# A Griffin-style encoder block on eight cores: the causal mask as two 64-row parts, and a reordered set-up

## The chip, the cores and the metric

The kernel runs on the 8 cores of one Trainium2 chip. Each core takes one of the 8 batch entries, and the cores exchange nothing. The metric is the device time of the slowest core in microseconds. Engines are named as in the profile: PE multiplies matrices (PEld is its loading of weights), ACT evaluates functions, DVE works elementwise, POOL does small steps and issues some DMAs, SP issues most DMAs. Each engine works through its own instructions in the order in which they are written.

## What is computed

The reference, cut to the parts that the change touches:

```python
def stick_breaking_attention(q, k, v):
    ...
    for start in range(0, s, Q_BLOCK):
        end = start + Q_BLOCK
        ...
        z = jnp.einsum('bhqd,bhkd->bhqk', qb, kb)
        t_idx = start + jnp.arange(Q_BLOCK)[:, None]
        s_idx = jnp.arange(end)[None, :]
        before = s_idx < t_idx
        log_keep = jnp.where(before, jax.nn.log_sigmoid(-z), 0.0)
        log_stick = lax.cumsum(log_keep, axis=3, reverse=True) - log_keep
        log_w = jax.nn.log_sigmoid(z) + log_stick
        w = jnp.where(before, jnp.exp(log_w), 0.0)
        outs.append(jnp.einsum('bhqk,bhkd->bhqd', w, vb))
    ...

def reference(x, norm_g, w_in, sgu_ln_g, sgu_ln_b, w_spatial, b_spatial, w_up_a, w_up_b, w_out, final_norm_g):
    ...
        h = rmsnorm(x, norm_g[l])
        proj = jnp.einsum('bsd,de->bse', h, w_in[l])
        q, k, v, z_a, u_b, v_b, z_b, g_a, g_b = jnp.split(proj, pts, axis=-1)
        y_a = stick_breaking_attention(...) * jax.nn.silu(z_a)
        y_b = spatial_gating(...) * jax.nn.silu(z_b)
        ...
        merged = jax.nn.sigmoid(g_a) * p_a + jax.nn.sigmoid(g_b) * p_b
        x = x + jnp.einsum('bsd,de->bse', merged, w_out[l])
    return rmsnorm(x, final_norm_g)
```

The sequence has 4096 positions of width 1024; there are 8 attention heads of 64, the weights of the spatial gating are masked in chunks of 64, and the roots are those of the RMS norm.

## The kernel before, in words

The sequence is cut into 32 blocks of 128 rows and 8 tiles of 512 rows. Two lists of steps, A_ORDER and B_ORDER, are worked through as "fills". A: for each block the mean square on ACT (`rms`, L906), its root on POOL (`pool_rs`, L1444), the normalised block on DVE (`hb`, L1121), its transposition on PE (`T`, L664), and for each tile t sixteen matmul groups `("mm", t, m)`: m 0 to 3 queries, 4 to 7 keys, 8 to 11 the gates of the attention branch (all L681), 12 to 15 values (L684), after each of which the differences of neighbouring values `dv` are made (L691, L693). B: the gating branch, the projections and the output. A fill goes into one of three PSUM banks; DVE or ACT empties it, and PE waits for a free bank.

The attention runs beside the fills. It has 32 chains, a tile of 512 queries and a pair of heads each; chains 0 to 3 belong to tile 0. A chain is made of units: `pe_z` writes the scores of 512 queries against 128 keys for both heads into one of two PSUM buffers `lp` (L787: two matmuls with 64 rows of contraction, one for each head, on the two halves of the array), ACT takes the sigmoid into a slot of a ring of 28 (L1010), DVE multiplies neighbouring slots (L1353), ACT takes a logarithm (L1020), PE sums logarithms (L801), ACT takes the exponential (L1026), DVE scales four slots (L1361), PE multiplies by the value differences (L819). Four units of each chain lie on the diagonal, 128 in all; there, two more matmuls (L791) with the identity as weights add a table of 0 and -30000 to the scores, one 128-row matmul of 512 columns for each head.

The order on each engine is written out: `PE_ORDER`, `ACT_ORDER`, `DVE_ORDER` and `SP_ORDER` say how many steps of which stream come next (on PE f for fills, a for scores and sums, o for outputs). POOL has its own sequence in `pool_main`: first the eight loads of the projection weights W1 (L1417), four roots, the multiply of the spatial weights by their mask (L1424), then the roots of the other blocks, and between these 37 pieces that rewrite the weights of B as bf16 in DRAM (`w_s`, L1448), beginning with block 8. SP issues the loads of x (L458), the constants, and the round trips through DRAM: normalised blocks `hT_s` (L499), queries `q_s` (stored L481, loaded L604), gates `za_s` (L488, L614), differences `dv_s` (L492, L626). An SP instruction that waits holds up all behind it. During the set-up the ring's slots 0 to 15 hold constants and slots 16 to 27 the first four blocks of x.

Of the kernel before, what the change touches and what calls it, by code (L numbers as in the profile page):

```python
# [22 lines left out]
def unpacked(text):  # L23
# [12 lines left out]
    "44f2a4f2a18f2a8f2a8f2a3f2a4f2a12f2a4f2a4f2a4f2a5f2a8f2a2faoa4f2a3fo2a3fo2a4fo2a4f2a4f2a4f2a5f2a8f2a"  # L36
    "2faoa4fo2a4f2o2a3f2a4f2a4f2a2f2a2f2a4f3aoao2ao2f2a3fo2a3f2a2f2a2f2a7f2a2f2a4f2o2a3fo2a3f2a3f2a3f2a4f"
    "4ao3f2af2o2a4f2a2f2a2f2a7f2a2f2a4f2o2a3fo2a3f2a3f2a2f2a3f2a4f4aoaoa2fo2a4f2a3f2af2a2f2a5f2a6f2a2f2a"
    "4f2o2a3f2o2a3f2a3f2a2f2a3f2a3f2a5f2a4fo2a2fo2aof2afof2a3f2a3f2af2a2fa2fa4f2a3f2a3f2o2aoao7a3f2a3f2af"
    "2a4f3o2a3fo2a3f2a3f2a4f4aofo2a3fo2a2f2a2f2a4f3a3f2o2a3f2a3f2afafa5f2a3f2a4fo2a3f2o4a2f2a6f2a2fao2a2f"  # L40
    "ao2a2f2a2fa4f2a2f2a2f2o2a2fo2a2f2a2f2a5f2afa3fo2a3fo2a3f2a3f2a5f4aof2o2a3f2a2f2a2f2a4f3a3f2o2a3f2a3f"
    "2afaf2afa5f2a3f2a4fo2a3f2o5afa3f2a4f2a2fao2a2fao2ao2a2f2a2fa4f2a2f2ao2ao4fo2a4f6a5f2afa6f2o2ao12f2a"
    "3f2a3f2a3f2a3f4ao5f2o2a3f2afafa3f2a3f2a5fa3f2a2foafa4f2o2a3f2a2f2a4f2a2f2a2f2a2o2f2a2fof2afafa3f2a2f"
# [43 lines left out]
def build_nc(S):  # L87
# [1323 lines left out]
    def pool_main(e):  # L1411
# [8 lines left out]
        for blk in range(4):  # L1420
            pool_rs(e, blk)
# [102 lines left out]
```

## Time and profile before

| | us |
|---|---|
| median of 3 runs (lowest, highest) | 1636.43 (1635.35, 1637.06) |
| the profiled execution | 1637.29 |
| its span, slowest core (core 7) | 1635.7 |
| spans of the eight cores | 1622.3 to 1635.7 |
| PE busy, share of the span | 1418.8, 87% |
| DVE busy | 1200.3, 73% |
| ACT busy | 1143.2, 70% |
| POOL busy | 157.9, 10% |

The page of the profile cuts the span in 40 slices and gives for each the busy tenths of the engines and the TensorE clock that was granted. It follows the chain that ended last back from the last instruction, and it groups instructions by line with the idle time before them and what ended it. The trace behind it answers by stretch of time, by line, by wait and in order of time. A busy share is an average over stages with different limits, so it is to be read by stretch.

### The profile page before, as it was taken

The page shows a single profiled execution, that of the slowest core. Times are in us where ns is not written, and L with a number is a line of the kernel's source. Part 1 is how long each engine was busy: PE and PEld are TensorE (multiplying, and loading weights), DVE is VectorE, ACT ScalarE, POOL GpSimd, SP SyncE. Part 2 cuts the span into 40 slices and gives each one's busy share as a digit, 9 for nine tenths or more (in the row PEclk, how much of TensorE's full clock was granted, in tenths as well). Part 3 has the DMA queues.
Part 4 walks back from the last instruction along what each step waited for, and adds up shares of the span by engine and source line. Part 5 has one row for each costly group of instructions (what it writes and reads, how often), then busy time and mean ns, then how long its engine had stood idle before and what let it go on. Part 6 is the DMA issues. An engine that isn't in the chain of part 4 may idle for free.

```text
span 1635.7 us, 26473 instructions; the slowest of 8 cores (1622.3 to 1635.7 us)
## 1 busy us (share of the span) xinstructions
PE 1418.8 (87%) x7287; PEld 564.4 (35%) x7287; DVE 1200.3 (73%) x1676; ACT 1143.2 (70%) x1420; POOL 157.9 (10%) x164
## 2 busy tenths in 40 slices
PE   2659998989899889889989888998998899899787
PEld 1324343334333333333333333333333333333233
DVE  2324566767669967886797698789779879878965
ACT  2224777878779777976895687688579668768951
POOL 2101111011001001100110010011011001101101
PEclk9779999989999999999999999999999999899998
DMA  9697776556634225333534334443354344336332
GB/s 189 183 151 140 160 160 135 122 102 139 131 100 171 85 97 196 135 96 109 198 120 124 137 133 162 148 181 104 108 204 155 107 153 152 117 125 226 142 135 91
DMA packets 123806, 229.87 MB, mean 141 GB/s; under 512 B 49808, under 2 KB 88080, under 8 KB 116496
## 3 DMA queue, kind: packets, MB, share of 16 engines
q1 hardware_dynamic: 80448, 195.66, 36.8%
q0 software_dynamic: 43216, 32.51, 12.4%
q8 instruction: 65, 1.06, 0.3%
q14 instruction: 77, 0.63, 0.1%
HBM read 202.05 MB, written 53.35 MB: 156 GB/s over the span
## 4 chain that ended last, share of the span: by engine, by line
PE 60%; ACT 12%; DVE 9%; issue 9%; DMA 8%; POOL 1%; DVEq 0%; ACTq 0%; SPq 0%; POOLq 0%
PE ps L726 11%; PE ps L681 8%; PE lp L787 8%; PE ps L819 7%; PE ps L759 6%; PE ps L749 5%; DVE ring L1361 4%; ACT ring L1010 4%; PE ps L719 4%; PE lp L791 3%; PE ps L684 3%; PE ps L713 2%; ACT L L1020 2%; DMA U<-x 2%; PE lp L801 2%
## 5 line engine op out<-in xcount | busy, mean ns | idle before, releaser
L1010 ACT ACTIVATE ring<-lp 128x1024 f16<-128x1024 f32 x576 | 563.4, 1028 | 191.1 <-PE lp L787 149.2
L1353 DVE TENSOR_TENSOR ring<-ring 128x1024 f16<-128x1024 f16 x500 | 341.9, 686 | 111.6 <-ACT ring L1010 104.2
L1361 DVE TENSOR_TENSOR ring<-ring,X 128x4096 f16<-128x4096 f16 x144 | 324.3, 2285 | 49.8 <-ACT X L1026 49.7
L726 PE MATMUL ps<-U 128*128 128x512 bf16 x1024 | 249.0, 390 | 7.1 <-DVE U L1095 4.0
L787 PE MATMUL lp<-q,kT 64*128 64x512 bf16 x1152 | 214.8, 414 | 30.3 <-ACT ring L1010 17.9
L681 PE MATMUL ps<-U 128*128 128x512 bf16 x768 | 183.4, 390 | 19.7 <-ACT kT L858 17.4
L819 PE MATMUL ps<-ring,dvb 128*64 128x512 f16 x1152 | 152.9, 396 | 32.1 <-DVE ring L1361 31.6
L726 PEld LDWEIGHTS ps<-U 128*128 128x128 bf16 x1024 | 96.5, 100 | 145.8 <-issue 48.1
L749 PE MATMUL ps<-U 128*128 128x512 bf16 x512 | 129.7, 395 | 8.9 <-DVE U L1276 4.7
L787 PEld LDWEIGHTS lp<-q,kT 64*128 64x128 bf16 x1152 | 68.1, 138 | 197.3 <-issue 195.7
L719 PE MATMUL ps<-U 128*128 128x512 bf16 x512 | 124.2, 388 | 4.9 <-ACT U L882 4.2
L759 PE MATMUL ps<-U 128*128 128x512 bf16 x512 | 120.0, 382 | 4.8 <-DMA U<-w_s 4.4
L681 PEld LDWEIGHTS ps<-U 128*128 128x128 bf16 x768 | 74.1, 100 | 115.1 <-issue 38.7
L801 PE MATMUL lp<-L,cstb 128*128 128x512 f16 x272 | 78.3, 412 | 38.2 <-ACT L L1020 37.6
L1246 DVE TENSOR_TENSOR U<-ps,U 128x512 f16<-128x512 f32 x116 | 77.5, 685 | 38.4 <-PE ps L749 33.7
L1438 POOL TENSOR_TENSOR st<-st,nh 128x1 f32<-128x1 f32 x32 | 27.9, 873 | 776.0 <-DVE st L1334 775.8
L819 PEld LDWEIGHTS ps<-ring,dvb 128*64 128x64 f16 x1152 | 60.0, 111 | 115.3 <-issue 83.4
L896 ACT ACTIVATE U<-ps 128x512 f16<-128x512 f32 x99 | 58.6, 601 | 58.3 <-PE ps L726 54.3
L1026 ACT ACTIVATE X<-lp 128x1024 f16<-128x1024 f32 x76 | 76.0, 1016 | 16.4 <-PE lp L801 15.9
L1020 ACT ACTIVATE L<-ring,tiny 128x1024 f16<-128x1024 f16 x76 | 84.4, 1142 | 1.3 <-DVE ring L1353 0.7
L791 PE MATMUL lp<-cstb 128*128 128x512 bf16 x256 | 78.9, 390 | 0.0
L1434 POOL TENSOR_TENSOR st<-st,nh 128x16 f32<-128x16 f32 x16 | 51.1, 3194 | 246.5 <-DVE st L1303 246.5
(102 smaller groups left out, 1501.6 us busy)
## 6 DMA issues: line engine op xcount, KB each, us to landing
U<-w_s SPq DMA_DIRECT2D x64, 768.0 KB, 4.8
U<-w_s SPq DMA_DIRECT2D x42, 1024.0 KB, 6.2
U<-x SPq DMA_DIRECT2D x60, 512.0 KB, 6.3
out<-U POOLq DMA_DIRECT2D x32, 512.0 KB, 3.5
hT_s<-U SPq DMA_DIRECT2D x8, 1024.0 KB, 8.0
U<-hT_s SPq DMA_DIRECT2D x8, 1024.0 KB, 8.1
dvb<-dv_s SPq DMA_DIRECT2D x20, 256.0 KB, 3.6
dvb<-dv_s SPq DMA_DIRECT2D x36, 128.0 KB, 3.5
```

The lines of the kernel that those rows point to most:

```text
L681: ins = e.matmul(ps, lhsT=W1[:, c, col:col + 128], rhs=hT1[t % 2][:, c, :], start=(c == 0), stop=(c == 7))
L719: ins = e.matmul(ps, lhsT=w[:, c, m * 128:(m + 1) * 128], rhs=hT3[:, c, :], start=(c == 0), stop=(c == 7))
L726: ins = e.matmul(ps, lhsT=w[:, o + c * 128:o + (c + 1) * 128], rhs=hT3[:, c, :], start=(c == 0), stop=(c == 7))
L749: ins = e.matmul(ps, lhsT=w[:, o + c * 128:o + (c + 1) * 128], rhs=(ya3 if kind == "pa" else gs3)[:, c, :], start=(c == 0), stop=(c == 3))
L759: ins = e.matmul(ps, lhsT=mT3[:, c, b * 128:(b + 1) * 128], rhs=w[:, c, :], start=(c == 0), stop=(c == 7))
L787: ins = e.matmul(ps[:, hh * 512:(hh + 1) * 512], lhsT=kT[HP[hh], p, base + i:base + 128 * G:G], rhs=qb[ch % 4][HP[hh], :], start=True, sto ...
L791: ins = e.matmul(ps[:, hh * 512:(hh + 1) * 512], lhsT=ident, rhs=NEGM[:, 3 - i:515 - i], start=False, stop=True)
L819: ins = e.matmul(OB[HP[hh], :], lhsT=dvb[b % 2][:, r0 + i, hh * 64:(hh + 1) * 64], rhs=ring[:, k % NRING, hh * 512:(hh + 1) * 512], start= ...
L1010: e.activation(out=ring[:, k % NRING, :], in_=ZP[TICK["z", k] % 2], func=AF.Sigmoid, scale=-0.125).then_inc(a_sig, 1)
L1020: e.activation(out=Lb[s % 3], in_=ring[:, kl % NRING, :], func=AF.Ln, bias=tiny).then_inc(a_ln, 1)
L1353: e.tensor_tensor(out=ring[:, k % NRING, :], in0=ring[:, (k - 1) % NRING, :], in1=ring[:, k % NRING, :], op=ALU.mult).then_inc(v_pr, 1)
L1361: e.tensor_tensor(out=ring[:, k:k + 4, :], in0=ring[:, k:k + 4, :], in1=Xb[s % 4].unsqueeze(1).to_broadcast([128, 4, 1024]), op=ALU.mult). ...
```

## The change

- The table of 0 and -30000 (NEGM) becomes STAIRS, 260 columns whose rows repeat after 64, and the identity becomes two weight matrices, UPPER and LOWER, which map those 64 rows on 128 keys. The columns of a diagonal unit are cut at 253 + i: below the cut with UPPER, above it with LOWER. For each part and head there is one matmul with 64 rows, in the order upper head 0, upper head 1, lower head 0, lower head 1, with the heads on the two halves of the array.
- POOL issues one weight load, then a root, two loads, a root, two loads, a root, two loads, a root, one load. The multiply of the spatial weights stands behind the root of block 7 instead of that of block 3, and the pieces of w_s begin with block 10.
- The constants come in two parts, the identity first. SP loads wsT, msk, lg and bsT after the last weight piece (`d_w1[5]`) and behind the x of block 7, ahead of the x of block 8; before, after the sixth piece to be issued (`d_w1[7]`) and ahead of the x of block 6. fg is loaded later.
- The queries and gates of tile 0 stay in the buffers of chains 0 to 3; their stores and loads fall away.
- Unit k uses ring slot (k + 16) mod 28. The sums over the spatial weights move from `("mm", 1, 0)` to `("mm", 1, 8)`, the bias made of them to `("mm", 2, 0)`.
- All four order tables are written anew.

```diff
 PE_ORDER = unpacked(
-    "44f2a4f2a18f2a8f2a8f2a3f2a4f2a12f2a4f2a4f2a4f2a5f2a8f2a2faoa4f2a3fo2a3fo2a4fo2a4f2a4f2a4f2a5f2a8f2a"
...
+    "43f2a2f2a21f2a7f2a9f2a3f2a2f2a4f2a14f2a4f2a4f2a5f2a8f2a2faoa4f2a4fo2a3f2a3fo2a4fo2a4f2a4f2a5f2a8f2a"
...
+    SLOT0 = 16
...
-    NEGM = cstb[:, 640:1155]
+    STAIRS = cstb[:, 640:900]
+    UPPER, LOWER = cstb[:, 900:1028], cstb[:, 1028:1156]
...
+    def slot(k):
+        return (k + SLOT0) % NRING
...
-        e.dma_start(out=c32, in_=cst_d).then_inc(d_cst, 16)
+        e.dma_start(out=c32[:, 0:128], in_=cst_d[:, 0:128]).then_inc(d_id, 16)
         yield 1
         sp_x1(e, 1)
         yield 1
         e.dma_start(out=g1, in_=g1_d).then_inc(d_g1, 16)
         yield 1
-        for blk in range(2, 6):
+        for blk in range(2, 4):
             sp_x1(e, blk)
             yield 1
-        e.wait_ge(d_w1[7], 16)
+        e.dma_start(out=c32[:, 128:NCST], in_=cst_d[:, 128:NCST]).then_inc(d_cst, 16)
+        yield 1
+        for blk in range(4, 6):
+            sp_x1(e, blk)
+            yield 1
+
+    def sp_setup2(e):
+        e.wait_ge(d_w1[5], 16)
...
+    def sp_setup3(e):
...
+            if kind == "hb" and a == 6:
+                yield from sp_setup2(e)
+            if kind == "mm" and a == 3 and m == 0:
+                yield from sp_setup3(e)
...
-            if kind == "mm" and m < 4:
+            if kind == "mm" and m < 4 and a > 0:
...
-            if kind == "mm" and 8 <= m < 12:
+            if kind == "mm" and 8 <= m < 12 and a > 0:
...
-                if h == 0:
+                if h == 0 and ch >= 4:
                     qt, p = chains[ch]
                     n = 4 * qt + p
-                    if ch >= 4:
-                        e.wait_ge(t_z, Q_UNITS[ch - 4])
-                    e.wait_ge(d_qs[n % 4], 16 * (n // 4 + 1))
+                    e.wait_ge(t_z, Q_UNITS[ch - 4])
+                    e.wait_ge(d_qs[n % 4], 16 * (n // 4))
...
-        for ch in range(NCH):
+        for ch in range(4, NCH):
...
-            if kind == "mm" and a == 1 and m == 0:
+            if kind == "mm" and a == 1 and m == 8:
...
-            for hh in range(2):
-                ins = e.matmul(ps[:, hh * 512:(hh + 1) * 512], lhsT=ident, rhs=NEGM[:, 3 - i:515 - i],
-                               start=False, stop=True)
+            cut = 253 + i
+            for part, lo, hi, o in ((UPPER, 0, cut, 3 - i), (LOWER, cut, 512, 0)):
+                for hh in range(2):
+                    ins = e.matmul(ps[:, hh * 512 + lo:hh * 512 + hi], lhsT=part[HP[hh], :],
+                                   rhs=STAIRS[HP[hh], o:o + hi - lo], start=False, stop=(hi == 512))
...
-        if k == 0:
-            e.wait_ge(v_cst, 1)
-            e.wait_ge(v_hb, 4)
+        if slot(k) == 0 and k < NRING:
+            e.wait_ge(v_cst, 2)
             e.wait_ge(g_wsb, 1)
             e.wait_ge(v_negb, 4)
+        if slot(k) == 8 and k < NRING:
+            e.wait_ge(v_hb, 4)
...
+            e.tensor_copy(out=qst[n % 4] if n >= 4 else qb[n], in_=bank(*x)).then_inc(v_f, 1)
...
-                e.tensor_tensor(out=zast[n % 4], in0=bank(*x), in1=zsig[n % 4], op=ALU.mult).then_inc(v_f, 1)
+                e.tensor_tensor(out=zast[n % 4] if n >= 4 else zab[n], in0=bank(*x), in1=zsig[n % 4], op=ALU.mult).then_inc(v_f, 1)
...
-        for j in (0, 1, 2, 3, 6, 7, 4, 5):
+        for n, j in enumerate((0, 1, 2, 3, 6, 7, 4, 5)):
             e.dma_start(out=W1[:, :, 256 * j:256 * (j + 1)],
                         in_=win_d[:, 256 * j:256 * (j + 1)].rearrange("(c p) n -> p c n", p=128)).then_inc(d_w1[j], 16)
-        e.wait_ge(g_nh, 1)
-        for blk in range(4):
-            pool_rs(e, blk)
-        e.wait_ge(d_ws, 16)
-        e.wait_ge(d_mk, 16)
-        e.tensor_tensor(out=wsT3.rearrange("p g t -> p (g t)"), in0=ws32, in1=mk32, op=ALU.mult).then_inc(g_wsb, 1)
+            if n == 0:
+                e.wait_ge(g_nh, 1)
+                pool_rs(e, 0)
+            if n in (2, 4, 6):
+                pool_rs(e, n // 2)
         n = 0
         for blk in range(4, NB):
             pool_rs(e, blk)
-            while n < NWC * (blk - 7) // (NB - 8):
+            if blk == 7:
+                e.wait_ge(d_ws, 16)
+                e.wait_ge(d_mk, 16)
+                e.tensor_tensor(out=wsT3.rearrange("p g t -> p (g t)"), in0=ws32, in1=mk32, op=ALU.mult).then_inc(g_wsb, 1)
+            while n < NWC * (blk - 9) // (NB - 10):
...
-    c[:, 640:1155] = np.where(4 * j >= cc - 3, NEG, 0.0)
+    cc = np.arange(260)[None, :]
+    c[:, 640:900] = np.where(4 * (j % 64) >= cc - 3, NEG, 0.0)
+    c[:, 900:1028] = np.where((j % 64 == s) | ((j % 64 == 63) & (s > 63)), 1.0, 0.0)
+    c[:, 1028:1156] = np.where(j % 64 == s - 64, 1.0, 0.0)
```

POOL, the start of its program, before (names are tiles, the arrow points from what is read; in brackets the semaphores an instruction waits for: v_ts is DVE's step ahead of a root, d_ws and d_mk the landing of the spatial weights and their mask):

```order
L1417 DMA U<-w_in 128x8x256 [waits d_x0_0,d_x0_1]
L1417 DMA U<-w_in 128x8x256 x7
L1444 TENSOR_TENSOR st<-st,nh 128x1 [waits g_nh,v_ts]
L1444 TENSOR_TENSOR st<-st,nh 128x1 [waits v_ts] x3
L1424 TENSOR_TENSOR wsb<-ring 128x1024 [waits d_ws,d_mk]
L1444 TENSOR_TENSOR st<-st,nh 128x1 [waits v_ts] x5
L1448 DMA w_s<-w_in 1024x1x512
```

POOL in the same place, after:

```order
L1461 DMA U<-w_in 128x8x256 [waits d_x0_0,d_x0_1]
L1491 TENSOR_TENSOR st<-st,nh 128x1 [waits g_nh,v_ts]
L1461 DMA U<-w_in 128x8x256 x2
L1491 TENSOR_TENSOR st<-st,nh 128x1 [waits v_ts]
L1461 DMA U<-w_in 128x8x256 x2
L1491 TENSOR_TENSOR st<-st,nh 128x1 [waits v_ts]
L1461 DMA U<-w_in 128x8x256 x2
L1491 TENSOR_TENSOR st<-st,nh 128x1 [waits v_ts]
L1461 DMA U<-w_in 128x8x256
L1491 TENSOR_TENSOR st<-st,nh 128x1 [waits v_ts] x4
L1474 TENSOR_TENSOR wsb<-ring 128x1024 [waits d_ws,d_mk]
L1491 TENSOR_TENSOR st<-st,nh 128x1 [waits v_ts] x3
```

The roots moved between the weight loads, and the multiply with its wait moved behind four more roots.

SP from the constants of the spatial gating on, before (v_hb is the normalised block that frees an x buffer, d_qs the landing of a query store):

```order
L440 DMA ring<-wsT 128x1024 [waits d_w1_7]
L442 DMA ring<-msk 128x1024
L444 DMA lgs<-lg 128x8
L446 DMA ring<-bsT 128x512
L448 DMA fgs<-fg 128x1024
L499 DMA hT_s<-U 128x4096 [waits a_f,v_f]
L481 DMA q_s<-U 128x512 [waits v_f]
L604 DMA q<-q_s 128x512 [waits d_qs_0]
L458 DMA U<-x 128x1024 [waits v_hb]
```

SP in the same place, after (rows that differ only in the tile's number are one row, with their count):

```order
L518 DMA hT_s<-U 128x4096 [waits a_f,v_f]
L473 DMA U<-x 128x1024 [waits v_hb] x2
L453 DMA ring<-wsT 128x1024 [waits d_w1_5]
L455 DMA ring<-msk 128x1024
L457 DMA lgs<-lg 128x8
L459 DMA ring<-bsT 128x512
L473 DMA U<-x 128x1024 [waits v_hb] x2
L511 DMA dv_s<-U 128x4x128 [waits a_f] x3
L518 DMA hT_s<-U 128x4096 [waits a_f,v_f]
```

The store of hT and the x of blocks 6 and 7 moved ahead of the constants, the query's store and load are gone, and the x of blocks 8 and 9 now stand right behind the constants and so behind the wait for the last weight piece.

PE at the first two units, before (lp0 and lp1 are the two score buffers; sizes are those of the output):

```order
L787 MATMUL lp0<-q0,kT 128x512 x2
L791 MATMUL lp0<-cstb 128x512 x2
L787 MATMUL lp1<-q0,kT 128x512 x2
L791 MATMUL lp1<-cstb 128x512 x2
L681 MATMUL ps5<-U 128x512 x8
```

PE at the first two units, after:

```order
L812 MATMUL lp0<-q0,kT 128x512 x2
L818 MATMUL lp0<-cstb 128x256 x4
L812 MATMUL lp1<-q0,kT 128x512 x2
L818 MATMUL lp1<-cstb 128x255 x2
L818 MATMUL lp1<-cstb 128x257 x2
L699 MATMUL ps5<-U 128x512 x8
```

Two matmuls of 512 columns became four of about 256; the units keep their place between the fills.

## Rows read from the trace of the kernel before

**Rows 1.** The page, part 4: the chain that ended last, by engine.

```profile
PE 60%; ACT 12%; DVE 9%; issue 9%; DMA 8%; POOL 1%; DVEq 0%; ACTq 0%; SPq 0%; POOLq 0%
```

**Rows 2.** Stretches: from:to us, length; busy us and count by engine; clock, DMA.

```profile
core 7: us, PE busy (x) PEld busy (x) DVE busy (x) ACT busy (x) POOL busy (x), PEclk, DMA share, GB/s
...
56.00:64.00 8.00, 8.00 (x31) 3.49 (x30) 1.28 (x1) 2.79 (x4) 0.45 (x1) 0.65 0.55 193
...
0.00:150.00 150.00, 85.10 (x405) 37.84 (x406) 42.48 (x66) 42.28 (x65) 24.61 (x35) 0.85 0.89 169
150.00:250.00 100.00, 95.65 (x521) 40.03 (x519) 63.34 (x87) 73.89 (x95) 16.59 (x23) 1.00 0.78 151
```

**Rows 3.** In order of time, 0 to 43 us: start, length, instruction, idle before.

```profile
11.42 7.19 POOL L1417 DMA_DIRECT2D U<-w_in  x8 [10.22 <-DMA ring<-x]
...
18.56 1.15 POOL L1444 TENSOR_TENSOR st<-st,nh 128x1 f32<-128x1 f32 x2
...
33.30 9.24 PE L681 MATMUL ps<-U 128*128 128x512 bf16 x32 [0.94 <-DVE U L1199]
```

**Rows 4.** In order of time, 43 to 83 us.

```profile
51.46 2.34 POOL L1424 TENSOR_TENSOR wsb<-ring 128x1024 bf16<-128x1024 f32 x1 [21.64 <-DMA ring<-msk]
...
55.84 1.01 PE L664 MATMUL ps<-cstb,U 128*128 128x128 bf16 x8 [13.29 <-DVE U L1121]
...
56.64 9.54 PE L681 MATMUL ps<-U 128*128 128x512 bf16 x32
...
66.47 7.07 PE L681 MATMUL ps<-U 128*128 128x512 bf16 x32
...
73.82 3.62 PE L684 MATMUL ps<-U 128*128 128x512 bf16 x16
...
82.69 0.41 PE L787 MATMUL lp<-q,kT 64*128 64x512 bf16 x2
```

**Rows 5.** The weight loads (L1417): us from issue to landing.

```profile
DMA to landing us min/median/max: 11.3/21.2/34.7
```

**Rows 6.** The chain in order of time, near 100 us: start, us, what.

```profile
94.50 24.32 DMA U<-x
```

**Rows 7.** Waits, 80 to 130 us: total, times, longest.

```profile
ACT U L906 <- DMA U<-x: 26.8, 3, 19.6
...
PE ps L681 <- ACT kT L858: 17.4, 1, 17.4
```

**Rows 8.** DMA issues of the whole span: count, KB each, us to landing.

```profile
w_s<-w_in POOLq DMA_DIRECT2D x3, 1024.0 KB, 25.8
...
ring<-msk SPq DMA_DIRECT2D x1, 512.0 KB, 9.9
```

**Rows 9.** Waits of SP's queue, 0 to 100 us.

```profile
SPq L603 <- DMA q_s<-U: 14.9, 2, 11.9
```

**Rows 10.** PE in order of time, 127 to 130 us: two diagonal units.

```profile
127.54 0.41 PE L787 MATMUL lp<-q,kT 64*128 64x512 bf16 x2
127.88 0.61 PE L791 MATMUL lp<-cstb 128*128 128x512 bf16 x2
128.42 0.41 PE L787 MATMUL lp<-q,kT 64*128 64x512 bf16 x2
128.76 0.61 PE L791 MATMUL lp<-cstb 128*128 128x512 bf16 x2
129.20 1.03 PE L681 MATMUL ps<-U 128*128 128x512 bf16 x4
```

**Rows 11.** In order of time near 614 us: two units off the diagonal.

```profile
614.04 0.21 PEld L787 LDWEIGHTS lp<-q,kT 64*128 64x128 bf16 x4 [0.41 <-issue]
614.05 0.66 PE L787 MATMUL lp<-q,kT 64*128 64x512 bf16 x4
...
614.64 0.82 PE L726 MATMUL ps<-U 128*128 128x512 bf16 x3
```

**Rows 12.** PE's waits of the whole span: total, times, longest.

```profile
PE lp L801 <- ACT L L1020: 37.6, 23, 4.9
```

**Rows 13.** The page, part 5: the group of Ln.

```profile
L1020 ACT ACTIVATE L<-ring,tiny 128x1024 f16<-128x1024 f16 x76 | 84.4, 1142 | 1.3 <-DVE ring L1353 0.7
```

More of the change, by code:

```diff
@@ L783, in pe_z @@
         if k == 0 or SBS[UNITS[k - 1][0]][0] != ch:
-            e.wait_ge(d_q[ch % 4], 16 * (ch // 4 + 1))
+            if ch >= 4:
+                e.wait_ge(d_q[ch % 4], 16 * (ch // 4))
+            else:
+                emptied(e, "mm", 0, p)
             emptied(e, "mm", qt, 4 + p)
+            if k == 0:
+                e.wait_ge(v_cst, 2)
         for hh in range(2):
@@ L819, in pe_o @@
                 ins = e.matmul(OB[HP[hh], :], lhsT=dvb[b % 2][:, r0 + i, hh * 64:(hh + 1) * 64],
-                               rhs=ring[:, k % NRING, hh * 512:(hh + 1) * 512], start=first, stop=(k == CH_END[ch]))
+                               rhs=ring[:, slot(k), hh * 512:(hh + 1) * 512], start=first, stop=(k == CH_END[ch]))
         ins.then_inc(t_o, 1)
@@ L1009, in act_sig @@
             e.wait_ge(t_o, (k - NRING) // 4 + 1)
-        e.activation(out=ring[:, k % NRING, :], in_=ZP[TICK["z", k] % 2], func=AF.Sigmoid,
+        e.activation(out=ring[:, slot(k), :], in_=ZP[TICK["z", k] % 2], func=AF.Sigmoid,
                      scale=-0.125).then_inc(a_sig, 1)
@@ L1019, in act_ln @@
             e.wait_ge(t_c, LAST_USE[s - 3] + 1)
-        e.activation(out=Lb[s % 3], in_=ring[:, kl % NRING, :], func=AF.Ln, bias=tiny).then_inc(a_ln, 1)
+        e.activation(out=Lb[s % 3], in_=ring[:, slot(kl), :], func=AF.Ln, bias=tiny).then_inc(a_ln, 1)
     def act_x(e, s):
@@ L1058, in dve_setup, with dve_consts @@
     def dve_setup(e):
+        e.wait_ge(d_id, 16)
+        e.tensor_copy(out=cstb[:, 0:128], in_=c32[:, 0:128]).then_inc(v_cst, 1)
+        yield 1
+    def dve_consts(e):
         e.wait_ge(d_cst, 16)
-        e.tensor_copy(out=cstb, in_=c32).then_inc(v_cst, 1)
+        e.tensor_copy(out=cstb[:, 128:NCST], in_=c32[:, 128:NCST]).then_inc(v_cst, 1)
         yield 1
@@ L1109, in dve_rest @@
             kind, a, m = x
-            if kind == "mm" and a == 1 and m == 0:
+            if kind == "mm" and a == 0 and m == 2:
+                yield from dve_consts(e)
+            if kind == "mm" and a == 2 and m == 0:
                 yield from dve_negb(e)
@@ L1126, in dve_rest @@
                 e.wait_ge(a_za, nth(*x))
-                e.tensor_tensor(out=zast[n % 4], in0=zsig[n % 4], in1=zsa, op=ALU.mult).then_inc(v_za, 1)
+                e.tensor_tensor(out=zast[n % 4] if n >= 4 else zab[n], in0=zsig[n % 4], in1=zsa, op=ALU.mult).then_inc(v_za, 1)
                 yield 1
@@ L1205, in dve_empty @@
             n = 4 * a + m
-            if n >= 4:
-                e.wait_ge(d_qs[n % 4], 16 * (n // 4))
-            e.tensor_copy(out=qst[n % 4], in_=bank(*x)).then_inc(v_f, 1)
+            if n >= 8:
+                e.wait_ge(d_qs[n % 4], 16 * (n // 4 - 1))
+            e.tensor_copy(out=qst[n % 4] if n >= 4 else qb[n], in_=bank(*x)).then_inc(v_f, 1)
         elif kind == "mm" and m < 8:
@@ L1352, in dve_pr @@
             e.wait_ge(v_pr, PR[k])
[L1353 removed]
+        e.tensor_tensor(out=ring[:, slot(k), :], in0=ring[:, slot(k - 1), :], in1=ring[:, slot(k), :],
                         op=ALU.mult).then_inc(v_pr, 1)
@@ L1366, in dve_y @@
         e.wait_ge(t_o, CH_END[ch] // 4 + 1)
-        e.wait_ge(d_za[ch % 4], 16 * (ch // 4 + 1))
+        if ch >= 4:
+            e.wait_ge(d_za[ch % 4], 16 * (ch // 4))
+        else:
+            emptied(e, "mm", 0, 8 + ch)
+            if ("mm", 0, 8 + ch) in EARLY:
+                e.wait_ge(v_za, nth("mm", 0, 8 + ch))
         emptied(e, "vl", qt, 0)
```

120 lines of the change are left out of this document (62 added, 58 removed).

## The prediction

> **What bounds the kernel now.** I read the shares of the engines first, then the stretches, then the set-up in order of time, then single matmuls. TensorE (PE) carries 60% of the chain that ended last [rows 1]. The stretches divide this: from 0 to 150 us PE is busy for 85.1 of 150 us, from 150 to 250 us for 95.65 of 100, with VectorE (DVE) at 63 and ScalarE (ACT) at 74 [rows 2]. So there are two targets. The first 150 us hold about 65 us of idle PE, put there by waits; after them a microsecond taken off PE's own work is mostly a microsecond off the end.
>
> In the first 150 us there are three holes. One: the first 512-column matmul starts at 33.30, since POOL issues all eight weight loads (7.19 us) before its first root at 18.56 [rows 3]. Two: 13.29 us before 55.84, where POOL stands in front of its multiply until the mask for the spatial weights has landed at 51.46, with the root of block 4 behind it [rows 4]. Three: 17.4 us near 120, put down to ACT's copies of the keys; ACT itself waited 19.6 us for one x load [rows 7], issued at 94.50 and 24.32 us under way [rows 6], while weight pieces of 1 MB, 25.8 us each [rows 8], were being rewritten in DRAM.
>
> **The change, part by part.** All sums go against the profiled execution, 1637.29 us (its span is 1635.7); the median of the runs is 1636.43, which is 0.9 less.
>
> *Roots between the weight loads.* The first root now follows one weight issue (0.90 us) instead of eight (7.19): 6.3 us earlier. The steps behind it (normalise, transpose, Square, three more roots, 14.7 us from 18.56 to 33.30) keep their order; the other roots wait for Squares further down this same chain, so the two issues now ahead of each are done by then. Gain 6.3. The first weights land 11.3 us after their issue [rows 5], at 22.7, before the new start at 27.0, so they don't take the gain back.
>
> *Root of block 4 ahead of the mask multiply.* The 13.29 us go, and so does what follows them: after that idle stretch the granted clock is 0.65 from 56 to 64 us [rows 2], between the levels of 1.2 and 2.4 GHz, and 32 matmuls take 9.54 us, the next 32 take 7.07 [rows 4]; 2.5 us more. Together 6.3 + 13.3 + 2.5 = 22.1 us for the first tile.
>
> *What is late next.* The first L684 group, at 73.82 [rows 4], would move to 51.7. It needs the last weight piece, issued near 17.7 (the eight issues end at 18.6 [rows 3]), which landed 34.7 us later [rows 5], at 52.4. So this wait is just touched: 0.7 us, or up to some 5 us, because the store of hT and two x loads now go out during the weight loads. Worse: SP now waits for that last piece before it issues wsT, msk, lg, bsT, and behind these the x of block 8. This x is issued near 55 and, if it takes as long as msk did, 9.9 us [rows 8], lands near 64. ACT's Square of block 8 waits for it, and behind it in ACT's queue stand the copies of dv that free the bank for the fourth L684 group, due near 57.5. I take 7 us for both waits together (2 to 13). Net for the first tile: 15 us (9 to 20).
>
> *First queries and gates kept on chip.* Eight stores and eight loads of 128 KB leave SP's queue. Those loads stood in front of x loads: SP waited 11.9 us for the first q_s store to land before it issued the first of these loads [rows 9]. That lay inside hole two; with the hole closed it would be the next thing late. Its own gain is 0, but the 15 us rest on it. The queries and gates go to their final buffers by the same DVE instructions.
>
> *Hole three.* The weight pieces start at block 10 instead of 8, so the x of blocks 8 to 11 meets none of them; ACT's Square of block 10 stands behind three key copies instead of ahead of all. Of the 17.4 us of wait [rows 7] and another slow pass like the 2.5 us above, 20 us, I take 17. The rest, or all of it, may come back one tile later, when the 1 MB pieces meet the hT store and the x of block 14: 0 to 20.
>
> *The mask.* Before, a diagonal unit is a pair of 64-row matmuls (they run beside one another) and two full 128-row matmuls of 512 columns. From start to start [rows 10]: pair to mask 0.34, mask to the next pair 0.54, mask to a full matmul 0.44. So a unit costs 0.88 us when another pair follows (63 of 128, counted in the order of PE), 0.78 when a full matmul does (65). After, the mask is two 64-row pairs of about 256 columns. No row shows such a pair. Two pairs of 512 columns in a row take 0.59 us, 614.05 to 614.64 [rows 11], one takes 0.34: the second adds 0.25. Spacing of full matmuls is 7.07/32, about 0.22 [rows 4], so half the columns take 0.11 off if the weight loads hide: 0.14; if they don't, the pair stays at 0.25. The four loads of two pairs are done in 0.21 us while the first pair runs [rows 11], 0.105 for a pair, which is nearer the low end: I take 0.16. A new unit is then 0.34 + 0.32 = 0.66 before a full matmul (gain 0.12), and 0.25 + 0.32 = 0.57 before another pair (gain 0.31). 65 x 0.12 + 63 x 0.31 = 27 us of PE; with 0.25 it is 4, with 0.14 it is 32. Of this I put three quarters on the path, since PE is the bound but the same waits for ACT and DVE stay: 20 us (3 to 32).
>
> A rule speaks against this. First the row: the loads of the second pair are finished at 614.25, within the first pair's matmuls and on the same rows of the array [rows 11]. The Trainium skill ("TensorE: Matmul & The Clock Gate", Part 3: Packing small matmuls) says that a weight load overlaps matmuls in flight only when its row group differs. By that rule the weights of the mask's lower part would wait for the matmuls of its upper part, and the sum would be that of rival (b); the row doesn't bear it out.
>
> *Order tables.* They are written anew throughout. In the places I read the steps keep their sequence nearly; I put 0 on it, -8 to +8. Ring slots beginning at 16 only let the first scores start before the set-up's constants are read: 0, since they come at 82.69 [rows 4] behind the first tile anyway, and move with it.
>
> **Sum.** 15 + 17 + 20 = 52 us: 1637.3 - 52 = 1585.3, and 0.9 less against the median: 1584.
>
> **Rivals.**
> (a) The x loads are late again, one tile on: hole three returns whole. For: the 1 MB pieces are only moved by two blocks. Against: they start further ahead of the hT store. 15 + 20 = 35: 1601.
> (b) The mask's pairs are bound by their weight loads, which wait for the pair before on the same rows: 0.25 each, so 15 + 17 + 3 = 35: 1601 too. Against it stand the four loads of rows 11.
> (c) Nothing is late: the last weights and the x of block 8 come in time, hole three closes whole, and all PE time saved counts: 20 + 20 + 32 = 72: 1564.
> (d) Slower: the new tables put each sum of logs (L801) so close behind its Ln (L1020) that PE stands at all of them. Now PE waits there 23 times, 37.6 us in all, 1.63 each [rows 12]; there are 76 Ln steps [rows 13]. The other 53 at the same price cost 86 us: 1584 + 86 = 1670. It decides from 52/1.63, that is 32 more such waits.
> (e) The gains are cancelled: the first tile's end stays where it was because the last weights, now sharing the DMA engines with 2 MB more, come 15 us later, hole three moves, and the mask gives 3: about 1634.
>
> **How the numbers follow.** Forecast 0.50, (a) 0.20, (b) 0.13, (c) 0.10, (d) 0.04, (e) 0.03. About 0.2%, 3 us, is what a measurement here can tell from no change. Forecast, (a), (b) and (c) are all faster: 0.93; (e) is the same: 0.03; (d) is slower: 0.04. The range: the best ends of all terms with the tables' 8 give 80 us, 1556, and the low end is put just above, at 1557; the high end is (a) with half the mask's gain, 15 + 10 = 25 us, 1612. Left out are (d), (e), (a) and (b) coming together (15 + 3: 1618) and part of (a) alone.
>
> **What will show it.** First 512-column matmul near 27 us (right) or after 32 (wrong); no PE gap over 3 us before 50 us, and one of 4 to 8 us near 57 to 65 that ACT's Square of block 8 ends; the first scores near 68 instead of 82.69; no wait of ACT for x over 6 us near 85 to 130. Start to start, a pair of 256 columns at 0.14 to 0.18 us; the mask's line some 20 to 30 us less PE time together with its switches. I am wrong if the first scores come after 75 us, if a unit before a full matmul still takes 0.78 us, or if PE's gaps after 150 us, where it is now idle for about a tenth, grow by more than the mask gives.

## The result and the profile after

The changed kernel takes 1568.91 us (median of four runs, 1565.72 to 1573.66) beside 1636.68 for the kernel before: a ratio of 0.959, 95% interval 0.956 to 0.962, or 68 us less. The forecast was 1584, 52 us less. The profiled run took 1565.72 us; its slowest core, core 3, has a span of 1563.7. Some executions are some per cent longer than the others of the same kernel, with a lower granted clock on some of the cores; the ratios, and the runs called compared, leave these out.

Lines of the kernel after are shifted: L681 is L699 now, L684 L702, the differences of the values L711 (L691 before), the scores L812, the mask L818, the sums of logs L828, their Ln L1052, ACT's Square L937.

The page of after, part 4, the chain by engine:

```profile
PE 51%; DMA 14%; DVE 11%; ACT 11%; issue 11%; SPq 1%; DVEq 1%; POOL 0%; ACTq 0%; POOLq 0%
```

PE's share fell from 60%, DMA's rose from 8 [rows 1]. The stretches of after (busy us and count by engine, clock, DMA share, GB/s):

```profile
0.00:150.00 150.00, 105.77 (x587) 49.11 (x587) 55.77 (x87) 58.87 (x86) 26.70 (x38) 0.92 0.92 175
150.00:250.00 100.00, 93.73 (x576) 40.51 (x575) 68.43 (x90) 77.08 (x97) 17.09 (x21) 0.98 0.93 161
```

In the first 150 us PE works 20.7 us more than before [rows 2]. PE of after in order of time (start, length, instruction, idle before):

```profile
24.56 8.66 PE L699 MATMUL ps<-U 128*128 128x512 bf16 x32 [0.94 <-DVE U L1238]
...
40.83 5.30 PE L699 MATMUL ps<-U 128*128 128x512 bf16 x16 [3.71 <-DMA U<-w_in]
...
46.41 7.07 PE L699 MATMUL ps<-U 128*128 128x512 bf16 x32
...
66.41 0.58 PE L711 MATMUL ps<-U,cstb 128*128 128x512 bf16 x1 [5.71 <-DVE U L1261]
...
67.22 3.62 PE L702 MATMUL ps<-U 128*128 128x512 bf16 x8
...
72.36 0.41 PE L812 MATMUL lp<-q,kT 64*128 64x512 bf16 x2
72.61 0.38 PE L818 MATMUL lp<-cstb 64*128 64x256 bf16 x4
72.83 0.38 PE L812 MATMUL lp<-q,kT 64*128 64x512 bf16 x2
73.04 0.38 PE L818 MATMUL lp<-cstb 64*128 64x255 bf16 x4
73.38 0.81 PE L699 MATMUL ps<-U 128*128 128x512 bf16 x3
...
124.19 0.58 PE L711 MATMUL ps<-U,cstb 128*128 128x512 bf16 x1 [8.32 <-ACT U L895]
```

The first 512-column matmul starts at 24.56 instead of 33.30 [rows 3]. The 13.29 us gap [rows 4] is gone; in its place stand 3.71 us for the fourth weight piece and 5.71 that lead back to ACT's Square of block 8, by way of DVE's queue (ACT, then DVE, in order of time):

```profile
64.11 1.06 ACT L937 ACTIVATE U<-U 128x1024 bf16<-128x1024 f32 x1 [8.72 <-DMA U<-x]
...
65.36 0.15 DVE L1153 TENSOR_SCALAR st<-st 128x1 f32<-128x1 f32 x1 [7.54 <-ACT U L937]
65.47 0.69 DVE L1261 CAST U<-ps 128x512 bf16<-128x512 f32 x1
```

Behind both waits PE works at a lower granted clock, 0.66 and 0.50 (stretches: busy us, clock, DMA):

```profile
41.00:46.00 5.00, 5.00 (x17) 1.89 (x16) 0.00 (x0) 0.60 (x1) 0.00 (x0) 0.66 1.28 154
66.00:72.00 6.00, 5.59 (x17) 2.27 (x18) 2.73 (x4) 0.60 (x1) 0.21 (x1) 0.50 0.20 46
```

The first scores come at 72.36 instead of 82.69. A diagonal unit takes 0.47 us from its scores to the next scores (72.36 to 72.83) and 0.55 to a full matmul (72.83 to 73.38); it was 0.88 and 0.78 [rows 10]. The 17.4 us near 120 [rows 7] are gone, and 8.32 us near 124 have come. The waits of the whole span (total, times, longest):

```profile
PE ps L711 <- ACT U L895: 21.9, 4, 8.3
PE lp L828 <- ACT L L1052: 21.3, 19, 2.0
...
ACT U L895 <- DMA dv_s<-U: 23.3, 4, 8.9
```

ACT's copies of dv (L895), and PE behind them, now wait for a store of dv that has not landed. The waits of the sums of logs for Ln fell from 37.6 to 21.3 us, the longest from 4.9 to 2.0 [rows 12].

PE's matmuls, the mask left out, stand in nearly the same sequence in all kernels here, 7031 of them. So the start of the one that has n of them ahead of it tells how far each kernel is ahead of the one before, in us (medians over the six cores of each profiled run whose trace has them all):

| kernel, n = | 32 | 192 | 320 | 448 | 1000 | 2000 | 4000 | last |
|---|---|---|---|---|---|---|---|---|
| before, at | 33 | 81 | 124 | 159 | 271 | 491 | 947 | 1617 |
| after | 8 | 8 | 27 | 24 | 28 | 36 | 57 | 73 |
| mask alone | 0 | -1 | -1 | 0 | 1 | 7 | 13 | 16 |
| set-up on old tables | 8 | 15 | 29 | 22 | 22 | 21 | 24 | 28 |
| set-up and mask on old tables | 8 | 14 | 31 | 23 | 23 | 28 | 35 | 37 |
| set-up and new tables, old mask | 8 | 9 | 26 | 23 | 24 | 26 | 35 | 40 |
| pieces from block 8 | 8 | 9 | 13 | 22 | 25 | 32 | 53 | 69 |
| the version that beats both | 8 | 19 | 37 | 39 | 31 | 50 | 69 | 88 |

The first 160 us give 24 us. The other 49 of after come bit by bit from there to the end.

### The profile page after: what moved, and what is told of

The parts are those of the page before. It is cut to its first block, busy times and chain, and to the rows that moved or that the text cites. A ratio compares the mean times of both kernels' runs of the same rounds, so it can differ in the third digit from the quotient of the medians.

```text
span 1563.7 us, 26955 instructions; the slowest of 8 cores (1549.3 to 1563.7 us)
## 1 busy us (share of the span) xinstructions
PE 1363.5 (87%) x7543; PEld 562.8 (36%) x7543; DVE 1197.8 (77%) x1677; ACT 1142.3 (73%) x1420; POOL 167.9 (11%) x164
## 4 chain that ended last, share of the span: by engine, by line
PE 51%; DMA 14%; DVE 11%; ACT 11%; issue 11%; SPq 1%; DVEq 1%; POOL 0%; ACTq 0%; POOLq 0%
PE ps L746 12%; PE lp L812 7%; PE ps L846 6%; PE ps L769 5%; PE ps L699 5%; DVE ring L1400 5%; PE ps L779 4%; DMA U<-x 4%; ACT ring L1042 4%; PE ps L739 3%; DMA dv_s<-U 3%; PE lp L828 2%; DMA y_s<-za 2%; DMA U<-w_in 2%; ACT L L1052 2%
## 5 line engine op out<-in xcount | busy, mean ns | idle before, releaser
L812 PE MATMUL lp<-q,kT 64*128 64x512 bf16 x1152 | 213.6, 415 | 30.7 <-ACT ring L1042 23.4
L699 PE MATMUL ps<-U 128*128 128x512 bf16 x768 | 185.0, 392 | 11.2 <-DMA U<-w_in 3.7
L746 PEld LDWEIGHTS ps<-U 128*128 128x128 bf16 x1024 | 94.5, 99 | 147.2 <-issue 49.3
L812 PEld LDWEIGHTS lp<-q,kT 64*128 64x128 bf16 x1152 | 67.7, 138 | 169.1 <-issue 166.5
L699 PEld LDWEIGHTS ps<-U 128*128 128x128 bf16 x768 | 72.2, 100 | 106.2 <-issue 34.4
L828 PE MATMUL lp<-L,cstb 128*128 128x512 f16 x272 | 74.2, 396 | 21.7 <-ACT L L1052 21.3
L1052 ACT ACTIVATE L<-ring,tiny 128x1024 f16<-128x1024 f16 x76 | 84.4, 1142 | 1.8 <-DVE ring L1392 1.3
L769 PEld LDWEIGHTS ps<-U 128*128 128x128 bf16 x512 | 46.6, 99 | 81.8 <-issue 34.8
L779 PEld LDWEIGHTS ps<-U 128*128 128x128 bf16 x512 | 47.9, 99 | 72.8 <-issue 21.4
```

Of the source, the lines that this page charges most:

```text
L699: ins = e.matmul(ps, lhsT=W1[:, c, col:col + 128], rhs=hT1[t % 2][:, c, :], start=(c == 0), stop=(c == 7))
L746: ins = e.matmul(ps, lhsT=w[:, o + c * 128:o + (c + 1) * 128], rhs=hT3[:, c, :], start=(c == 0), stop=(c == 7))
L769: ins = e.matmul(ps, lhsT=w[:, o + c * 128:o + (c + 1) * 128], rhs=(ya3 if kind == "pa" else gs3)[:, c, :], start=(c == 0), stop=(c == 3))
L779: ins = e.matmul(ps, lhsT=mT3[:, c, b * 128:(b + 1) * 128], rhs=w[:, c, :], start=(c == 0), stop=(c == 7))
L812: ins = e.matmul(ps[:, hh * 512:(hh + 1) * 512], lhsT=kT[HP[hh], p, base + i:base + 128 * G:G], rhs=qb[ch % 4][HP[hh], :], start=True, sto ...
L828: ins = e.matmul(ps[:, hh * 512:(hh + 1) * 512], lhsT=nLater if j == s else nOnes, rhs=Lb[j % 3][:, hh * 512:(hh + 1) * 512], start=(j == ...
```

## The experiments

My theory after the comparison: PE's own time for the diagonal units fell by 63 x 0.41 + 65 x 0.23 = 41 us, not by 27, and nearly all of it is on the path; the set-up gives the rest. Rivals: the forecast's sizes (20 and 32), and a gain that PE's waits take back.

**The mask alone.** The kernel before with its tables and set-up, and

```diff
-            for hh in range(2):
-                ins = e.matmul(..., lhsT=ident, rhs=NEGM[:, 3 - i:515 - i], ...)
+            for part, lo, hi, o in ((UPPER, 0, cut, 3 - i), (LOWER, cut, 512, 0)):
+                for hh in range(2):
+                    ins = e.matmul(..., lhsT=part[HP[hh], :], rhs=STAIRS[HP[hh], o:o + hi - lo], ...)
```

> The kernel before with its own order tables and its own set-up; only the mask is in 64-row parts. Theory: the units of a diagonal cost PE 0.878 and 0.784 us before and 0.461 and 0.532 after, 43 us over the 128 units, and nearly all of it lies on the path, so about 1594 us (1588 to 1602). Rival, the forecast's own term: 27 us of PE of which three quarters count, 1617. Second rival: PE's waits for ACT and DVE take the gain back and the 68 us come from the set-up, 1622 or more.

Measured: 0.986 (0.978 to 0.994), the compared runs from 1614.9 to 1625.4, some 20 us less than before. The theory falls: the units are as short as in after (medians 0.46 and 0.53 us), yet only about half of what they save arrives. The time lies near the rivals, 1617 and 1622, and can't tell these apart.

**The set-up and the tables, with the old mask.** The diff above, the other way round, in the kernel after.

> The kernel after with its order tables and its set-up, but the mask as before, two full matmuls of 512 columns. Theory: the set-up is worth the 29 us by which step 450 to 700 of PE comes earlier in the trace of after, so 1608 us (1600 to 1613), first scores near 72 us. Rival, the forecast's split: set-up 32, so 1605, which this run can hardly tell from the theory. Second rival, the set-up gives most of the 68 us: 1590 or less.

Measured: 0.970 (0.961 to 0.980), runs of 1593.8 to 1595.9. Neither theory nor forecast: this half gives some 45 us, 32 at the least. The start times show why: 23 us have come by the 448th matmul, another 17 come later, where the set-up is long over. The order tables are what is left; a run of their own follows below.

**No mask at all**, and **the mask's four matmuls in another sequence**:

```diff
-            for part, lo, hi, o in ((UPPER, 0, cut, 3 - i), (LOWER, cut, 512, 0)):
-                for hh in range(2):
+            for hh in range(2):
+                for part, lo, hi, o in ((UPPER, 0, cut, 3 - i), (LOWER, cut, 512, 0)):
```

> The kernel after with the mask left out: the future positions aren't taken out of the scores, so the output is another. It prices what is left of the mask. Theory: PE is still the bound, and a unit without mask would be about 0.20 us shorter on either kind (0.461 to 0.25, 0.532 to 0.34), 26 us over 128 units: 1543 us (1540 to 1552). Rival: ACT and DVE hold the path by now, and the rest of the mask is free: 1563 or more.

> The kernel after with the four matmuls of the mask in another sequence: both parts of the first head, then both of the second, so that neighbours use the same 64 rows of the array. Theory: the halves of the array work side by side only when the next matmul is on the other half; the mask then takes three times 0.11 us instead of two, 0.11 x 128 = 14 us more, 1583. Rival one: four short matmuls are paced by their issue at 54 ns each whatever rows they use: 1569, no change. Rival two: on the same rows each load of weights waits for the matmul before it as well, 0.2 us and more per unit: 1595 or later.

No mask: 0.949 (0.942 to 0.956), the compared runs between 1553 and 1567. That is about 10 us less than after by the times and 16 by the ratios, where PE would save 26. Both named times missed; what is left of the mask counts in part, as the mask's saving did, but the interval is too wide to say for how much.

Other sequence: 0.950 (0.943 to 0.958). It isn't slower. PE of that kernel in order of time:

```profile
73.76 0.41 PE L812 MATMUL lp<-q,kT 64*128 64x512 bf16 x2
74.00 0.38 PE L818 MATMUL lp<-cstb 64*128 64x256 bf16 x4
74.22 0.38 PE L812 MATMUL lp<-q,kT 64*128 64x512 bf16 x2
```

Four matmuls of some 256 columns take 0.22 us, as in after. Rival one holds: which half of the array the neighbour uses makes no difference here. The Trainium skill ("TensorE: Matmul & The Clock Gate", Part 3: Packing small matmuls) lets a load of weights overlap matmuls in flight only on another row group. Here the trace disagrees with that rule, as [rows 11] did: in this sequence every second matmul and its load follow one on the same rows, and the four still take 0.22 us. Its compared runs lie some 8 us below those of after in the middle, but in another set of runs and with a wide interval; I don't claim a gain.

**The tables.** The kernel after with the order tables of before on all engines (steps that only one kernel has are put in or taken out), once with the new mask, once with the old one.

```diff
-PE_ORDER = unpacked("43f2a2f2a21f2a7f2a9f2a3f...")
+PE_ORDER = unpacked("44f2a4f2a18f2a8f2a8f2a3f...")
...
```

> The kernel after, unchanged, as the base of the other kernels of this call. Both theories: the same ratio to the kernel before as the first time, 0.959 with an interval of 0.956 to 0.962.

> The kernel after, its set-up and its mask, but with the order tables of before on all four engines (steps that only one of the two kernels has are put in or taken out where they belong). The new mask on the old tables gave about 20 us, on the new tables about 30 beside the old mask, and in the trace PE's wait for Ln ahead of the sums of logs fell from 37.6 to 21.3 us. Theory: the new tables hold the rest, about 13 us: 13 us slower than after in the same call (8 to 20), with the waits of the sums for Ln back at 33 to 40 us. Rival, the forecast's term: the tables are worth nothing, within 4 us of after.

> The set-up of after alone: old mask and the order tables of before (steps that only one of the two kernels has are put in or taken out). Theory: the set-up alone gives the 22 to 25 us by which steps 700 to 1250 of PE came earlier with the old tables, 1612 to 1616 beside 1638, a ratio of 0.984 to 0.987. Rival, the forecast's terms: 15 and 17, that is 32, 1606, a ratio of 0.980. Second rival: the set-up's gain is mostly the new tables' and it gives 10 us or less, 0.994 or more.

Measured: after again 0.961 (0.958 to 0.964); old tables with the new mask 0.978 (0.977 to 0.980), with the old mask 0.987 (0.985 to 0.989), as the theory for that run said. So the tables are worth 29 us (1637.9 x 0.0177) in one and the same set of runs, twice what the theory said and far from the forecast's zero. PE's waits for Ln in the kernel on old tables are back:

```profile
PE lp L828 <- ACT L L1052: 38.4, 23, 4.9
```

and behind a long one PE is slow as well (in order of time):

```profile
931.45 1.90 PE L739 MATMUL ps<-U 128*128 128x512 bf16 x8
937.41 2.72 PE L828 MATMUL lp<-L,cstb 128*128 128x512 f16 x6 [4.06 <-ACT L L1052]
939.92 3.53 PE L739 MATMUL ps<-U 128*128 128x512 bf16 x8
```

The same eight matmuls take 1.90 us ahead of the wait and 3.53 after it, and the granted clock there is 0.50, the lower of its two levels (stretch: busy us, clock, DMA):

```profile
937.00:943.00 6.00, 5.59 (x14) 1.96 (x14) 4.18 (x6) 5.90 (x8) 2.93 (x1) 0.50 0.00 0
```

The four kernels side by side, from their pages (us of the slowest core):

| set-up of after, with | span | PE busy | PE not busy | sums wait for Ln |
|---|---|---|---|---|
| old tables, old mask | 1612.8 | 1423.2 | 189.6 | 37.1 |
| old tables, new mask | 1597.3 | 1386.1 | 211.2 | 38.4 |
| new tables, old mask | 1594.0 | 1411.0 | 183.0 | 20.2 |
| new tables, new mask (after) | 1563.7 | 1363.5 | 200.2 | 21.3 |

Down a pair, the mask takes 37 or 48 us off PE, of which 22 or 17 come back as time in which PE waits: 15 us of span on the old tables, 30 on the new ones. Across, the tables take 12 or 23 us off PE's busy time and 7 or 11 off its idle time. The 17 us less wait for Ln are the one large item that shows among the waits in both pairs, and part of it comes back as other waits. I have not tried that item without the rest of the tables, nor one engine's table alone.

Each row of this table is one core of one execution, so the splits are rough. By the medians over the six cores whose trace has all matmuls, the mask takes 29 or 43 us off PE and 20 or 11 come back; the tables take 5 or 19 off PE's busy time and 6 or 15 off its idle time. The clock may have a part in it: over the compared runs and all cores the mean granted clock is 0.963 in the set-up on old tables and 0.958 with the mask added, and on the new tables 0.963 and 0.962 (0.959 in after again). How much of the gain that took is not shown.

**Roots last.** In the kernel after, POOL's first four roots behind all eight weight issues again:

```diff
-            if n == 0:
-                pool_rs(e, 0)
-            if n in (2, 4, 6):
-                pool_rs(e, n // 2)
+        for blk in range(4):
+            pool_rs(e, blk)
```

> The kernel after with one part undone: POOL issues all eight weight loads before its first four roots. Theory, the forecast's term: the first 512-column matmul comes 6.3 us later (30.9 instead of 24.6) and the end with it, 1577 (+4 to +9 beside after). Rival: the first tile ends by what lands last (the fourth weight piece near 40.7, the last near 55.0, the x of block 8 near 64), so first scores stay within 2 us of 72.4 and the time within 3 us of after.

Measured: 0.956 (0.954 to 0.959), no slower than after. PE of that kernel in order of time:

```profile
30.67 1.87 PE L699 MATMUL ps<-U 128*128 128x512 bf16 x4 [0.94 <-DVE U L1238]
...
48.18 7.07 PE L699 MATMUL ps<-U 128*128 128x512 bf16 x32
...
73.55 0.41 PE L812 MATMUL lp<-q,kT 64*128 64x512 bf16 x2
```

The first 512-column matmul is 6.1 us later, the 46.41 group 1.8, the first scores 1.2. The rival holds: in the first tile, what lands last sets the end. The 6.3 us of this step are worth nothing on the path of this kernel.

**Pieces from block 8.**

```diff
-            while n < NWC * (blk - 9) // (NB - 10):
+            while n < NWC * (blk - 7) // (NB - 8):
```

> The kernel after with one part undone: the pieces of the weight rewrite start at block 8 again. Theory, the forecast's term: the wait for x near 85 to 115 is back (ACT over 10 us for one x), 10 to 17 us slower than after. Rival: the pile of 1 MB pieces costs as much wherever it stands, only one tile earlier, and the wait of 8.3 us near 124 goes in exchange: within 4 us of after.

Measured: 0.959 (0.957 to 0.962), the same as after. PE of that kernel, in order of time, then ACT's waits from 70 to 130 us:

```profile
84.15 5.30 PE L699 MATMUL ps<-U 128*128 128x512 bf16 x16 [4.07 <-ACT U L895]
...
108.03 7.17 PE L699 MATMUL ps<-U 128*128 128x512 bf16 x24 [7.61 <-ACT kT L889]
```

```profile
ACT U L937 <- DMA U<-x: 10.5, 1, 10.5
```

The x wait is back, as the theory said, and the wait near 124 is gone, as the rival said; the start times are 15 us behind after at the 320th matmul and 2 at the 448th. The rival decides: the postponed start moves the wait by one tile and gains nothing.

**Four buffers for the stores of dv.**

```diff
+    dvst += [fg[:, 256 * i:256 * (i + 1)].bitcast(F16).rearrange(...) for i in range(2)]
...
-                e.activation(out=dvst[a % 2], ...
+                e.activation(out=dvst[a % 4], ...
```

> The kernel after with four buffers instead of two for the stores of dv during the first pass (the two new ones lie in the place of the final gain, which is loaded after that pass). In the trace of after PE waits 21.9 us in four places for ACT's copies of dv, and ACT 23.3 us in four places for the landing of the store two steps before. Theory: the buffers are what it lacks; the gaps of 8.3 us near 124, 7.0 near 288 and 5.2 near 393 go and it is 10 to 18 us faster than after. Rival: the DMA engines are the bound there (93% busy from 150 to 250 us), and the next landing, of x or of the load of dv, stops the same engines: within 4 us of after.

Measured: 0.956 (0.952 to 0.960), 4 us less than after beside it, with intervals that overlap. The waits for dv stores are gone, and this stands in their place (PE in order of time, then ACT's waits from 70 to 260 us):

```profile
151.13 2.29 PE L701 MATMUL ps<-U 128*128 128x512 bf16 x5 [10.49 <-ACT kT L891]
```

```profile
ACT U L939 <- DMA U<-x: 32.1, 5, 13.0
```

In after ACT waited 19.0 us for x in that stretch. By the slowest core the rival holds, and the landing that is next takes over. The mean span of all eight cores over the compared runs fell more, from 1559.3 to 1551.6 us, so the buffers give something, though less than the 10 to 18 named.

**The x of block 8 first, and four dv buffers.**

```diff
-            if kind == "hb" and a == 6:
-                yield from sp_setup2(e)
             if kind == "hb" and 4 <= a and a + 2 < NB:
                 sp_x1(e, a + 2)
+            if kind == "hb" and a == 6:
+                yield from sp_setup2(e)
...
-            if blk == 7:
+            if blk == 8:
                 e.wait_ge(d_ws, 16)
...
```

> As dv4, and in the first tile the x of block 8 is issued ahead of the four loads of wsT, msk, lg and bsT, POOL's multiply by the mask stands behind the root of block 8, and the first store of hT goes out behind the x of block 9. Theory: the 5.7 us gap before 66 us, the slow pass behind it (about 2.5) and the 3.7 us gap before 41 go as well: first scores at 62 to 66 us instead of 72, and 6 to 10 us faster than dv4. Rival: the first scores come earlier, but the waits for x, dv and weights of the second tile take it back: within 3 us of dv4.

Measured: 0.949 (0.947 to 0.950), the compared runs from 1550.2 to 1553.7, 18 us less than after in the same set. It beats both kernels, and the one with four buffers alone by 14 us, more than the 6 to 10 named. The first store of hT also goes out later in it, behind the x of block 9, so these steps are tried together. PE in order of time:

```profile
53.05 5.08 PE L704 MATMUL ps<-U 128*128 128x512 bf16 x15 [3.14 <-DMA U<-w_in]
...
63.05 0.41 PE L814 MATMUL lp<-q,kT 64*128 64x512 bf16 x2
...
142.12 3.41 PE L701 MATMUL ps<-U 128*128 128x512 bf16 x8 [9.76 <-ACT kT L891]
```

The first scores come at 63.05, 9.3 us earlier than in after. The wait before 142 us is the next x, for which ACT stood 12.29 us.

**The weight pieces spread by bytes**, on top of that: small pieces first, the five of 1 MB over blocks 14 to 31.

```diff
-            while n < NWC * (blk - 9) // (NB - 10):
-                pool_wc(e, n)
+            while n < NWC and sum(KBS[i] for i in WC_ORDER[:n + 1]) <= sum(KBS) * (blk - 9) // (NB - 10):
+                pool_wc(e, WC_ORDER[n])
```

> As combo, and the pieces of the weight rewrite go out by bytes instead of by number: the small ones first, the five of 1 MB spread over blocks 14 to 31, with the same first and last block. In the trace of combo ACT waits 12.3 us for the x that lands at 140.2, while four pieces of 1 MB or half of it, issued from 83.7 to 103.2, land only at 102.7 to 141.4, and PE waits 9.8 us at 142. Theory: that pile is the cause; the 9.8 us gap and a slow pass of 2.5 us go, 8 to 14 us faster than combo: ratio to before 0.940 to 0.944. Rival: the wait only moves to the tile where the big pieces go now, within 3 us of combo, 0.947 to 0.951.

Measured: 0.959 (0.954 to 0.963), slower than without it; neither theory. The stretches of its slowest core, core 1 (busy us, clock, DMA share), and under them those of the same core without the spreading:

```profile
0.00:150.00 150.00, 123.71 (x651) 55.66 (x652) 63.94 (x97) 66.96 (x97) 29.72 (x42) 0.88 0.97 175
150.00:300.00 150.00, 128.74 (x707) 53.00 (x705) 93.25 (x117) 104.27 (x127) 20.35 (x26) 0.87 0.85 129
```

```profile
0.00:150.00 150.00, 108.52 (x628) 50.73 (x629) 61.52 (x94) 63.02 (x93) 28.93 (x41) 0.94 0.99 182
150.00:300.00 150.00, 135.49 (x817) 58.40 (x815) 105.71 (x131) 118.33 (x144) 24.70 (x29) 0.98 0.76 145
```

PE is busy 15 us more in the first 150, but at a granted clock of 0.88 instead of 0.94, and then loses more at 0.87 from 150 to 300. On core 3 of the same run the clock was 0.99 in the first stretch; against the same core without the spreading it was 19 us ahead at its 640th matmul (the mask counted) and had nothing left at the 1600th. From 150 to 300 us its clock was 0.91 instead of 0.95, and PE was busy 122.54 us instead of 132.32, so waits took part of it as well. Why the clock was lower, and which wait held core 3, stays open.

## Why the prediction was right and wrong

The sign and the range held, and the forecast was 15 us too high, by errors that partly cancel. Term by term:

- *Roots between weight loads* (6.3): the first matmul moved by 8.7, not 6.3, since the x for which POOL's first weight load waits lands earlier as well (8.14 instead of 10.77 us; only 128 of the constants' columns are now loaded ahead of it). On the path it is worth nothing (roots last).
- *Root of block 4 ahead of the mask multiply* (15.8): the gap went, and the 32 matmuls at 46.41 take 7.07.
- *What is late next* (7): 5.71 us behind the Square of block 8, at the place and of the size that was named, though the last link was DVE's cast of the values, in DVE's queue behind its step for block 8, and not ACT's copies of dv. But also 3.71 at 40.83, where I had said that no gap over 3 us would come before 50: the fourth weight piece, issued at 12.71, landed at 40.69. First scores 10 us earlier, not 15. What the sum left out is the slow pass behind each new wait, though it had counted one in hole two: 16 matmuls take 5.30 us at 40.83 instead of 3.62, and the way from 66.41 to the first scores takes 5.95 where the same matmuls took 3.13 in the kernel before (79.22 to 82.35). These 4.5 us, and 3.6 us more of waiting than the 7 (3.71, 5.71, and 1.21 for the last weight piece), outweigh the 2.4 us by which the first matmul came earlier than I had said. Issuing that x first, with the mask multiply and the first store of hT moved back, took a further 9 us off.
- *Hole three* (17): in its place 8.3 us one tile later. The set-up on old tables is 29 us ahead at the 320th matmul and 22 at the 448th, so 7 us are handed back there. ACT's longest wait for x from 70 to 130 us is 4.0, as the forecast said (under 6). But the reason I gave, the later start of the pieces, fails: with the old start the time is the same. Also it was stores of dv, not the x of block 14, that were late first. What else shortened hole three (eight stores and loads fewer in SP's queue is the candidate) wasn't tried alone.
- Set-up together: 32 forecast, 21 measured on the old tables (1638.5 x 0.0127).
- *The mask* (27 us of PE, 20 on the path): the 20 on the path was about right, by luck: two errors cancel. A 256-column pair costs 0.11 us, below my low end of 0.14, and the scores' pair ahead of it takes 0.25 instead of 0.34, as PE no longer changes there between 64-row and 128-row matmuls; so 41 us of PE. Of these, 15 us arrive on the old tables, a third, and on the new ones 24 by the medians of the runs and 30 by the profiled spans, three fifths to three quarters.
- *Order tables* (0, -8 to +8): this is the step that failed. They are worth 21 us with the old mask (1615.4 to 1594.4) and 29 with the new one. I had read the places around the set-up, found the same sequence nearly, and put a zero on the other 1400 us. The row that mattered was in my hands, 37.6 us of waits of the sums for Ln [rows 12], and I used it for a rival in which they grow. They fell.

Of the rivals, (a) came in part (one tile on, half the size), (b) is refuted by the units of 0.47 and 0.55, (d) by the waits for Ln, (e) by the first scores, 10 us earlier. (c) was nearest in its time, 1564, but not in its reasons: things were late, and hole three did not close whole; what made up for it were the tables.

## What to carry to other kernels

Where a table sets the order of the whole program, price it over the whole program: take each large wait that a new order could shorten and put a range on it in both directions. Time taken off the bound engine need not arrive: here a third to a half of it did under the old order of steps, and three fifths to three quarters under the new one. A wait of the bound engine is to be priced with the slow pass behind it, wherever the sum puts a new one. Moving a burst of DMA later is no gain by itself, and closing one landing wait shows the next one, so the order of landing in a start-up is worth planning as a whole.

## What the runs showed of the hardware

- Two 64-row matmuls on the two halves of the array and two more behind them take 0.22 us for 256 columns each, in either sequence of the four. From scores (64 rows) to a mask of 64 rows it takes 0.25 us, to a mask of 128 rows 0.34 [rows 10]: a change between the two kinds costs some 0.1 us. The Trainium skill ("TensorEngine Tiling (Array Packing)", Key Properties) says that a change of the tiling mode drains the engine. The trace agrees so far that the change costs 0.09 us here; the drain itself shows in no row.
- After 4.06 us of waiting, 14 matmuls of 512 columns took about 6 us at a granted clock of 0.50, eight of them 3.53 where they took 1.90 ahead of the wait: it cost another 2.5 to 3 us.
- A store of dv is 128 KB. In after the first three, issued from 65 to 78 us, landed in 2.0 us each; two issued from 106 to 109 us, beside weight pieces, took 17.2 and 19.0 us. Pieces of 1 MB issued from 93 to 99 us took 13.6, 22.6 and 32.3 us.
